# The beginning of a one-layer hybrid encoder: first projection weights as two loads, first activations in another order

### Which function is being tuned?

```python
def mixer_block(h, w_in, ...):                       # h = rms_norm(x, norm1_w), x has 512 prompt + 64 sample rows
    proj = h @ w_in                                   # (576, 1024) @ (1024, IN_COLS)
    aq, ak, av, bq, bk, bv, bglr, bog, cz, cxbc, cdt = jnp.split(proj, offsets, axis=-1)
    ...                                               # A: band attention on aq, ak, av
    gq, gk, gv = heads(bq), heads(bk), heads(bv)      # B: gated linear attention
    glog = jax.nn.log_sigmoid(bglr @ gla_w_gate_up + gla_b_gate) / GATE_TAU
    gla_s, go = chunked_scan(gla_block, gla_s0, (gq, gk, gv, glog))
    ...
    dt = jax.nn.softplus(cdt + dt_bias)               # C: conv on cxbc, then the state-space scan
    ssm_s, sy = chunked_scan(ssd_block, ssm_s0, (sx, dt, a, sb, sc))
    ...
    return concat(att, gla_out, ssm_out) @ w_out, ...

def reference(...):
    for xp in (x_prompt, x_sample):
        xp = xp + mixer_block(rms_norm(xp, norm1_w), ...)
        xp = xp + hier_moe(rms_norm(xp, norm2_w), ...)   # 16 experts, 2 picked per row
        y = rms_norm(xp, final_norm_w)
```

### What was edited?

Weights: the first group comes as two loads. The values, gate and dt columns (276 columns of 1024 rows) are queued behind the first two tiles and four of the nine parameter loads, under a semaphore of their own; then tiles 2 and 3, the query and key columns, and tile 4. The other five parameter loads are issued from ScalarE's queue. ScalarE: the scale of tile i follows the square of tile i+1 at the start, and of tile i itself from tile 2 on (before: two squares between). TensorE: after tiles 0 and 1 are turned, the natural product of tile i and the turning of tile i+2 alternate; the turned queries and keys come last. VectorE and ScalarE follow in that order, and the ring slot's last reader is now the second half of the keys.

```diff
--- before.py
+++ after.py
@@ -291,7 +291,7 @@
             return wring[:, :, :].rearrange("p s c -> p (s c)")[0:ROWS[i], i * D:(i + 1) * D]
 
         def w_done(g):
-            return sum(32 if k == G_B or k >= G_EXP else 16 for k in range(g % NSLOT, g + 1, NSLOT))
+            return sum(32 if k >= G_EXP else 16 for k in range(g % NSLOT, g + 1, NSLOT))
 
         def shared_in(g):
 
@@ -440,7 +440,8 @@
             pe.wait_ge(S("params_in"), 16 * 9)
             o = fill("par", 4)
             done(tr(o[:, 0:NPAR], prow[0:NPAR, :], ident[0:NPAR, 0:NPAR]), "par")
-            for i in range(NT):
+
+            def turn_x(i):
                 r = ROWS[i]
                 pe.wait_ge(S("x_normed"), i + 1)
                 for hf in range(2):
@@ -449,14 +450,8 @@
                         last = tr(o[:, k * r:k * r + r], x_in(i)[:, (4 * hf + k) * P:(4 * hf + k + 1) * P], ident[0:r, 0:r])
                     done(last, ("xT", i, hf))
 
-            pe.wait_ge(S("state_in"), 16 * HC)
-            o = fill("s0T", 4)
-            for j in range(2):
-                last = tr(o[:, j * PC:(j + 1) * PC], yt[0:PC, j * P:(j + 1) * P], ident[0:PC, 0:PC])
-            done(last, "s0T")
-            drained(pe, ("xT", NT - 1, 0))
-            drained(pe, ("xT", NT - 1, 1))
-
+            turn_x(0)
+            turn_x(1)
             def proj_T(w, c0, m, half, b):
 
                 for k in range(KD):
@@ -483,16 +478,26 @@
                 pe.wait_ge(S(f"w{g % NSLOT}_in"), w_done(g))
 
 
+            pe.wait_ge(S("values_in"), 32)
+            w = ring(G_B, B_W)
+            for i in range(NT):
+                fill(("bv", i), i % 2)
+                drained(pe, ("xT", i, 0))
+                drained(pe, ("xT", i, 1))
+                done(proj_nat(w, 2 * P, HB * DV + RANK + HC, i, i % 2), ("bv", i))
+                if i + 2 < NT:
+                    turn_x(i + 2)
+            pe.wait_ge(S("state_in"), 16 * HC)
+            o = fill("s0T", 4)
+            for j in range(2):
+                last = tr(o[:, j * PC:(j + 1) * PC], yt[0:PC, j * P:(j + 1) * P], ident[0:PC, 0:PC])
+            done(last, "s0T")
+
             landed(G_B)
-            w = ring(G_B, B_W)
             for j, nm in enumerate(("bq", "bk")):
                 for n, half in enumerate(HALVES):
                     fill((nm, n), 2 * j + n)
                     done(proj_T(w, j * P, P, half, 2 * j + n), (nm, n))
-            for i in range(NT):
-                fill(("bv", i), i % 2)
-                done(proj_nat(w, 2 * P, HB * DV + RANK + HC, i, i % 2), ("bv", i))
-
             def gla_gate():
                 for n in range(2):
                     o = fill(("lr", n), 2 + n)
@@ -1021,20 +1026,19 @@
                 sp.dma_start(dst, src).then_inc(S(sem), 16)
 
             rows = lambda a: a.rearrange("(k p) -> k p", p=P)
+            columns = lambda c, n: w_in[0, :, c:c + n].rearrange("(k p) c -> p k c", p=P)
             load(x_in(0), tile_x(0), "x0_in")
+            load(x_in(1), tile_x(1), "x1_in")
             load(prow[G1:G1 + 8, :], rows(norm1_w[0]), "params_in")
             load(prow[G2:G2 + 8, :], rows(norm2_w[0]), "params_in")
             load(prow[GCW:GCW + 16, :], conv_w[0].rearrange("t (j p) -> (t j) p", p=P), "params_in")
             load(prow[GCB:GCB + 4, :], rows(conv_b[0]), "params_in")
-            load(prow[GBG:GBG + 1, :], rows(b_gate[0]), "params_in")
-            load(prow[GGN:GGN + 1, 0:DV], gla_norm_w, "params_in")
-            load(prow[GGN:GGN + 1, DV:2 * DV], gla_norm_w, "params_in")
-            load(prow[GSN:GSN + 2, :], rows(ssm_norm_w[0]), "params_in")
-            load(prow[GCS:GCS + 12, :], state_conv[0, 0].rearrange("t (j p) -> (t j) p", p=P), "params_in")
-            for i in range(1, NT):
-                load(x_in(i), tile_x(i), f"x{i}_in")
-            for at, c, n in ((0, C_BQ, 512 + RANK), (512 + RANK, C_DT, HC)):
-                load(ring(G_B, B_W)[:, :, at:at + n], w_in[0, :, c:c + n].rearrange("(k p) c -> p k c", p=P), "w0_in")
+            load(ring(G_B, B_W)[:, :, 2 * P:512 + RANK], columns(C_BQ + 2 * P, 512 + RANK - 2 * P), "values_in")
+            load(ring(G_B, B_W)[:, :, 512 + RANK:512 + RANK + HC], columns(C_DT, HC), "values_in")
+            load(x_in(2), tile_x(2), "x2_in")
+            load(x_in(3), tile_x(3), "x3_in")
+            load(ring(G_B, B_W)[:, :, 0:2 * P], columns(C_BQ, 2 * P), "w0_in")
+            load(x_in(4), tile_x(4), "x4_in")
             load(rtab[:, :], rel_table[0], "table_in")
             bc = lambda a, r: a.broadcast_to([P, r])
             load(small[:, A_AL:A_AL + HC], bc(a_log, HC), "ssd_params_in")
@@ -1062,7 +1066,7 @@
             filled(sp, ("xT", NT - 1, 1))
             load(stage[:, :, 0:WA], cache_k[0, 0].rearrange("(c p) h d -> p c (h d)", p=P), "cached_k_in")
 
-            last_use = {G_B: ("bv", NT - 1), G_XBC: ("xbc", 3, 1), G_OG: ("ogz", NT - 1), G_Q: ("q", 7), G_K: ("k", 7),
+            last_use = {G_B: ("bk", 1), G_XBC: ("xbc", 3, 1), G_OG: ("ogz", NT - 1), G_Q: ("q", 7), G_K: ("k", 7),
                         G_V: ("v", NT - 1), G_WO0: ("wo", NT - 1, 0), G_WO1: ("wo", NT - 1, 1)}
             for g in (G_Q, G_K, G_V, G_WO0, G_WO1):
                 filled(sp, last_use[g - NSLOT])
@@ -1329,26 +1333,24 @@
                     act.wait_ge(S(sem), i)
                 a(dump, src, ACT.Square, accum_out=small[0:rows, A_SSQ + i:A_SSQ + i + 1]).then_inc(S(sem), 1)
 
-            full(act, "par")
-            free(a(par[:, 0:NPAR], bank[4][:, 0:NPAR], ACT.Copy), "par")
-            for i in range(NT + 2):
-                if i < NT:
-                    act.wait_ge(S(f"x{i}_in"), 16)
-                    squares(i, ROWS[i], x_in(i).rearrange("p (a b) -> p a b", a=2), mixT[0:ROWS[i], 0:2, 0:512], "norm1_sq")
-                if i >= 2:
-                    j = i - 2
-                    act.wait_ge(S("norm1_rms"), j + 1)
-                    a(x_in(j), x_in(j), ACT.Copy, scale=small[0:ROWS[j], A_RS + j:A_RS + j + 1]).then_inc(S("x_normed"), 1)
-            act.wait_ge(S("ssd_params_in"), 48)
-            a(small[:, A_NA:A_NA + HC], small[:, A_AL:A_AL + HC], ACT.Exp).then_inc(S("a_exp"), 1)
-            full(act, "s0T")
-            free(a(hst[:, 1, :, :], bank[4][:, 0:2 * PC].rearrange("p (j c) -> p j c", j=2), ACT.Copy), "s0T")
-
-            for n, half in enumerate(HALVES):
-                full(act, ("bq", n))
-                free(a(qB[:, half], bank[n][:, 0:HALF], ACT.Copy, scale=DK ** -0.5), ("bq", n))
-            act.wait_ge(S("zeroed"), 1)
-            for i in range(NT):
+            def param(dst, src):
+                act.dma_start(dst, src).then_inc(S("params_in"), 16)
+
+            param(prow[GBG:GBG + 1, :], b_gate[0].rearrange("(k p) -> k p", p=P))
+            param(prow[GGN:GGN + 1, 0:DV], gla_norm_w)
+            param(prow[GGN:GGN + 1, DV:2 * DV], gla_norm_w)
+            param(prow[GSN:GSN + 2, :], ssm_norm_w[0].rearrange("(k p) -> k p", p=P))
+            param(prow[GCS:GCS + 12, :], state_conv[0, 0].rearrange("t (j p) -> (t j) p", p=P))
+
+            def square_x(i):
+                act.wait_ge(S(f"x{i}_in"), 16)
+                squares(i, ROWS[i], x_in(i).rearrange("p (a b) -> p a b", a=2), mixT[0:ROWS[i], 0:2, 0:512], "norm1_sq")
+
+            def scale_x(i):
+                act.wait_ge(S("norm1_rms"), i + 1)
+                a(x_in(i), x_in(i), ACT.Copy, scale=small[0:ROWS[i], A_RS + i:A_RS + i + 1]).then_inc(S("x_normed"), 1)
+
+            def place_v(i):
                 r = ROWS[i]
                 o = full(act, ("bv", i))
                 if i == NT - 1:
@@ -1357,11 +1359,35 @@
                     a(lrn[0:r, i, :], o[r:2 * r, HB * DV - m:HB * DV + RANK - m], ACT.Copy)
                     a(bv[0:r, i, m:HB * DV], o[r:2 * r, 0:HB * DV - m], ACT.Copy)
                     free(a(bv[0:r, i, 0:m], o[0:r, 0:m], ACT.Copy), ("bv", i))
-                    continue
+                    return
                 a(dtw[0:r, 0, i * HC:(i + 1) * HC], o[0:r, HB * DV + RANK:HB * DV + RANK + HC], ACT.Copy)
                 a(lrn[0:r, i, :], o[0:r, HB * DV:HB * DV + RANK], ACT.Copy)
                 free(a(bv[0:r, i, :], o[0:r, 0:HB * DV], ACT.Copy), ("bv", i))
 
+            square_x(0)
+            full(act, "par")
+            free(a(par[:, 0:NPAR], bank[4][:, 0:NPAR], ACT.Copy), "par")
+            square_x(1)
+            scale_x(0)
+            scale_x(1)
+            square_x(2)
+            scale_x(2)
+            square_x(3)
+            scale_x(3)
+            act.wait_ge(S("zeroed"), 1)
+            place_v(0)
+            square_x(4)
+            scale_x(4)
+            for i in range(1, NT):
+                place_v(i)
+            act.wait_ge(S("ssd_params_in"), 48)
+            a(small[:, A_NA:A_NA + HC], small[:, A_AL:A_AL + HC], ACT.Exp).then_inc(S("a_exp"), 1)
+            full(act, "s0T")
+            free(a(hst[:, 1, :, :], bank[4][:, 0:2 * PC].rearrange("p (j c) -> p j c", j=2), ACT.Copy), "s0T")
+
```

(39 more changed lines are left out.)

### What does the profiler show before the change?

The page is one execution under the profiler, slowest core; times in us unless marked ns, Lnnn a source line. Parts: engine busy times, 40 slices in busy tenths (PEclk is TensorE's granted clock), DMA queues, the critical chain, the costliest instruction groups (busy, mean ns, idle before and its releaser), DMA issues.

```text
span 604.4 us, 8597 instructions
## 1 busy us (share of the span) xinstructions
PE 529.9 (88%) x3186; PEld 297.3 (49%) x3186; DVE 260.1 (43%) x751; ACT 164.4 (27%) x438; POOL 107.6 (18%) x144
## 2 busy tenths in 40 slices
PE   1999999989999999989999999973699999999820
PEld 1777774545777775434555555542333333333200
DVE  1701265757676763533556555336423222211004
ACT  5302244243222323123444343210111121112103
POOL 4000001314141322200000000001632212221213
PEclk9899999999999999989999999985599999999985
DMA  7851206003002102236545020769279999999738
GB/s 238 298 169 59 81 1 210 0 2 139 1 2 76 65 1 65 95 111 232 184 153 204 1 106 36 296 232 324 58 235 337 348 350 338 345 362 331 175 59 305
DMA packets 63999, 100.03 MB, mean 166 GB/s; under 512 B 10365, under 2 KB 43312, under 8 KB 63926
## 3 DMA queue, kind: packets, MB, share of 16 engines
q1 hardware_dynamic: 53962, 78.26, 37.1%
q0 software_dynamic: 4448, 13.39, 9.0%
q10 hardware_dynamic: 5548, 7.83, 3.6%
HBM read 85.01 MB, written 17.08 MB: 169 GB/s over the span
## 4 chain that ended last, share of the span: by engine, by line
PE 50%; DVE 4%; issue 4%; DMA 3%; ACT 1%; POOL 1%; DVEq 0%; SPq 0%; POOLq 0%
PE bank L941 14%; PE bank L843 9%; PE bank L962 7%; PE bank L575 3%; PE bank L788 2%; PE bank L807 2%; PE bank L925 2%; PE bank L771 2%; PE bank L865 2%; PE bank L827 1%; DMA weight_ring<-x_rows 1%; DMA x_rows<-expert_y,router_index 1%; PE bank L854 1%; DMA expert_x<-h_rows,router_index 1%; PE bank L948 1%
## 5 line engine op out<-in xcount | busy, mean ns | idle before, releaser
L941 PE MATMUL bank<-weight_ring,expert_xT 128*32 128x512 f32 x336 | 79.8, 600 | 0.0
L941 PE MATMUL bank<-gate_up,expert_xT 128*32 128x512 f32 x432 | 72.8, 610 | 1.3 <-ACT expert_xT L1582 0.6
L560 PE MATMUL bank<-hT,weight_ring 128*128 128x288 f32 x256 | 69.9, 410 | 0.0
L843 PE MATMUL bank<-weight_ring,mixT 128*128 128x512 f32 x128 | 60.0, 602 | 0.0
L1188 POOL TENSOR_TENSOR small<-small 128x1 f32<-128x1 f32 (+5 forms) x25 | 18.6, 752 | 198.8 <-DVE small L1656 198.8
L560 PEld LDWEIGHTS bank<-hT,weight_ring 128*128 128x128 f32 x256 | 47.0, 190 | 10.9 <-issue 0.5
L463 PE MATMUL bank<-hT,weight_ring 128*128 128x288 f32 x192 | 49.3, 418 | 1.2 <-ACT gla_v L1359 0.9
L962 PE MATMUL bank<-down,expert_hiddenT 128*32 128x512 f32 x288 | 43.6, 595 | 2.2 <-issue 1.8
L463 PEld LDWEIGHTS bank<-hT,weight_ring 128*128 128x128 f32 x192 | 37.2, 195 | 12.3 <-issue 1.9
L941 PEld LDWEIGHTS bank<-gate_up,expert_xT 128*32 128x32 f32 x432 | 20.2, 112 | 36.4 <-issue 35.6
L2125 DVE TENSOR_TENSOR expert_hidden<-bank,expert_silu 128x256 f32<-128x256 f32 x12 | 5.1, 425 | 73.8 <-ACT expert_silu L1569 73.8
(11 more groups left out here) (329 smaller groups left out, 824.3 us busy)
## 6 DMA issues: line engine op xcount, KB each, us to landing
down<-in_exp_w_down SPq DMA_DIRECT2D x12, 1024.0 KB, 11.7
weight_ring<-in_w_in SPq DMA_DIRECT2D x5, 2048.0 KB, 9.2
gate_up<-in_exp_w_gate SPq DMA_DIRECT2D x18, 512.0 KB, 10.1
gate_up<-in_exp_w_up SPq DMA_DIRECT2D x18, 512.0 KB, 10.3
weight_ring<-in_exp_w_gate SPq DMA_DIRECT2D x14, 512.0 KB, 8.8
weight_ring<-in_exp_w_up SPq DMA_DIRECT2D x14, 512.0 KB, 10.0
weight_ring<-in_w_out SPq DMA_DIRECT2D x2, 2048.0 KB, 8.2
down_ring<-in_exp_w_down SPq DMA_DIRECT2D x4, 1024.0 KB, 11.3
```

The costliest lines, as they stand in the source:

```text
L560: last = mm(o[:, 0:HALF], w[:, k, j * P:(j + 1) * P], hT[:, k, half], start=(k == 0), stop=(k == KD - 1))
L843: last = mm(bank[3][0:ROWS[i], 0:512], mixT[:, k, T0[i]:T0[i] + ROWS[i]], ring(G_WO0 + hf, 512)[:, k, :], start=(k == 0), stop=(k == KD - 1))
L941: last = mm(o[t, :], xgT[:, q % 2, k, t], w[:, k], start=(k == 0), stop=(k == KD - 1))
```

### How fast was the old version?

| | before |
|---|---|
| time, median of three | 605.67 us (605.45 to 607.72) |
| profiled execution, its own time | 606.17 us |
| its span | 604.4 us |
| TensorE matmul busy | 529.9 us (88%) |
| TensorE weight load busy | 297.3 us (49%) |
| VectorE, ScalarE, GpSimd busy | 260.1, 164.4, 107.6 us |
| mean granted TensorE clock, share of full | 0.953 |
| granted clock in 15-22, 22-24, 24-26, 26-56 us | 1.00, 0.55, 0.60, 1.00 |
| TensorE matmul busy in 10-15, 15-20, 20-22 us | 2.13, 4.74, 1.44 us |
| TensorE matmul busy in 56-116, 116-176, 176-236 us | 58.36, 54.23, 56.34 us |

### What did the forecast say?

TensorE was taken to set the pace. From a first product at about 13 us, 17.1, 15.5, 4.6, 2 and 0.7 us put the conv columns at about 53 us, 4 to 5 us earlier, giving 601.0 us (597.5 to 603.8).

### What happened to the run time?

Change in run time: -1.1%.

| | before | after |
|---|---|---|
| time, median of four | 606.69 us (605.45 to 607.91) | 599.29 us (597.6 to 599.99) |
| ratio after to before | | 0.9893, 95% interval 0.9865 to 0.992 |
| the profiled execution, its own time | 606.17 us | 599.47 us |
| its span | 604.4 us | 597.9 us |
| TensorE matmul busy | 529.9 us (88%) | 527.3 us (88%) |

The kernel became 1.1% faster. The following lines are the timeline of the kernel after, TensorE's part and four rows of ScalarE, 0 to 60 us (start, busy us, engine, line, operation, count, idle before). They answer to the earlier trace rows.

The account below looks back on a forecast made before the run.

Parts of the forecast that it names:

- nearly all of it reaches the end: Whole kernel: of the 4 to 5 us gained by the conv columns, nearly all should reach the end, TensorE staying over 90% busy.
- The warning that GpSimd's chain of the linear attention might eat some: Linear attention, after the conv columns: some gain may be lost where GpSimd's chain sets the pace; no size given.
- The start at about 13 us: TensorE's first natural product: predicted to start at about 13 us, not 22.
- the earlier first turning by 2 to 3 us: TensorE's first turning: 2 to 3 us earlier than 11.67 us, as tile 0's scale no longer waits for tile 2's square.
- The weights of the natural products, forecast for about 12 us: First weight load: half of the weights (1.1 MB) should be there by about 12 us.
- The sum for the start of the conv columns: TensorE's conv columns: predicted to start at about 53 us, against 57.37 us before, 4 to 5 us earlier.
- The turning of tiles 2 to 4 and of the state: TensorE before the conv columns: these turnings were put at about 4.6 us.
- the low clock was charged 2 us again: First dense products on TensorE: the same 2 us lost to the low clock as before (granted 0.55).
- the 17.1 + 2: TensorE before the conv columns: 17.1 us of natural products plus 2 us lost to the low clock.
- the other terms: Before the conv columns: 15.5 us of queries and keys, and perhaps 0.7 us of waits.
- The wait of 0.88 us: Start of the conv columns: the 0.88 us wait for the last values to leave their bank falls away.
- The way to slower: Natural products: gaps keep the clock near 0.55, adding 8 us or more, about 609 us; slower by over 0.5% had 0.06.

### Why was the prediction right?

The prediction was 601.0 us (597.5 to 603.8), faster with a chance of 0.75; measured were 599.29 us, 0.9893 of before (0.9865 to 0.992).

**The main cause.** In the old kernel no projection could start before all five row tiles had been normalised and turned (22.13 us), although TensorE was little used until then. The change lets it run the natural products (values, gate input and dt, one product per tile) of tiles 0 to 2 while tiles 2 to 4 are scaled and turned, so TensorE's product work starts at 13.41 us. What shows it: with everything changed except that all tiles are turned first, the first product started at 21.47 us, a fixed mark of TensorE's work (the gate input turned) stood at 64.42 us instead of 58.07 us, and the time was 1.0007 of the old kernel's (0.9985 to 1.0028). Up to the conv columns, the block of work behind these products, the changed kernel gained 7.12 us: 1.98 us by the earlier first turning, 2.40 us of idle time, and 2.74 us by which the same matmuls were busy for less time.

**It needs all three parts.** With the new orders but the weights loaded as before, TensorE waited 5.97 us for the weights, and the kernel took 1.0042 of the old time. With the new loads but the old orders, the first product started at 25.02 us, and it took 1.0043. With all of the change but ScalarE's old order (two squares ahead of the first scale) the mark was 3.73 us later and the time 603.71 us, against 599.66 us for the changed kernel measured beside it. Each part left out gives back half of the gain or more, so the parts can't be priced one by one and added up.

**That nearly all of it reaches the end** was right. The lead was 7.14 us at the mark (the gate input turned), 6.9 us at the first expert, 7.0 us at the last gate and up products, and 6.5 us at the end of the span. The warning that GpSimd's chain of the linear attention might eat some did not come true: TensorE's waits for it are 5.3 us in total in both profiles.

**The start at about 13 us** was right (13.41), as was the earlier first turning by 2 to 3 us (1.98, at the edge). What held it in the changed kernel: ScalarE, with the first square done, was idle for 2.05 us until the norm parameters had landed and been turned; their transpose on TensorE started at 7.00 us, where it started at 5.63 us in the old kernel. No run moves these parameters alone, so what they cost is not measured. The weights of the natural products, forecast for about 12 us, were there at 9 to 10 us and held nothing up.

**The size was underestimated.** The sum for the start of the conv columns comes to 52.9 us (called 53), and they began at about 50.25 us. Two terms were too large. The turning of tiles 2 to 4 and of the state was put at 4.6 us. That is what the same work took in the old kernel, 3.41 + 0.43 + 0.46 + 0.34 = 4.64 us:

```profile
16.92 3.41 PE L449 MATMUL bank<-ident,att_v 128*128 128x128 f32 x16
20.42 0.43 PE L449 MATMUL bank<-ident,x_last_tile 64*128 64x64 f32 x4
21.11 0.46 PE L449 MATMUL bank<-ident,x_last_tile 64*128 64x64 f32 x4 [0.27 <-DVE hT L1669]
21.46 0.34 PE L455 MATMUL bank<-ident,ssd_tmp 64*128 64x64 f32 x2
```

Part of these ran at the lower speed: a 128x128 transpose has a median of 421 ns there and of 272 ns once TensorE runs at full speed. Between products, at full speed, the eight transposes of a tile took 1.04 us, and all these turnings 1.04 + 1.04 + 0.71 + 0.33 = 3.12 us. And the low clock was charged 2 us again, where only the first product was slower, 4.64 against 3.89 us, 0.75 us. Taken from one block's start to the next, so that overlapping ends are not counted twice, the turnings took 2.7 us of the 4.6, and the natural products 18.0 us of the 17.1 + 2. That is 3.0 us less; the first product started 0.4 us later than forecast, and the other terms were right to 0.1 us. The balance is the error in the stage, 2.65 us.

**The wait of 0.88 us** for values to leave their bank was said to fall away. It did not; it moved. The last natural product and the first queries share bank 0, so the queries now wait 0.62 us for ScalarE to empty it, and the conv columns no longer wait.

**The way to slower** was a clock that stays low because of pauses between turnings and products. There were no such pauses: TensorE was idle for 0.64 us between 9.69 and 50.25 us. The mechanism itself is real in this kernel: with the orders changed but the weights loaded as before, the granted clock fell to 0.50 during the pause of 5.97 us and stayed there for the first 4.4 us of the products, of which the first took 6.16 us. The Trainium skill, "TensorE: Matmul & The Clock Gate", Part 1 (The HAM clock gate), has TensorE at 1.2 GHz by default and after idle time, and at 2.4 GHz after sustained work; by that rule the traces agree, at either level, for the start of the program and for this pause. For the fall in the old kernel, told next, idle time is no full account: in the 3.20 us ahead of it TensorE paused for 0.83 us in all, in short pauses.

**What the clock gave.** The old kernel's clock fell to 0.50 between 22.2 and 25.6 us, just as its products began; TensorE had been busy 2.37 of the 3.20 us before that. The 64 matmuls of queries and keys took 17.45 us; in the changed kernel they take two thirds of 23.52 us, 15.7 us. That is 1.8 us of the 2.74 us by which the same matmuls were busy for less time. In the old kernel with useless turnings in the pauses they took 15.79 us, without the fall. So this term seems to come from keeping TensorE busy, as a by-product of the interleaving; it rests on one profile of each kernel. It is not the main cause: it is 1.8 of 7.12 us, and in the two kernels without the interleaving in which queries and keys ran at full speed there was next to nothing to show for it. With the pauses filled the products started 1.4 us later, the gate input was turned 0.3 us earlier than in the old kernel, and the time was 607.7 us; with the new loads alone (queries and keys in 15.76 us) it was turned 1.2 us later. Turning all tiles first brought no such fall either, but there TensorE ran at the lower speed from 9.6 us until into its first products, which took 16.68 us instead of 15.04.

**Left open:** how far the medians, which are a few microseconds apart from single spans, depend on falls of the clock that come in one execution and not in another, as at 129 us in a second profile of the changed kernel. How often the old kernel's fall at 22 us comes is not known: it has one profile. With the orders alone and with the loads alone the medians were 3.2 us over the old kernel's, of which the mark accounts for 1.1 and 1.2 us.

### What carries over to other kernels?

When an engine waits at the start for a chain of small steps on several tiles, look for real work that needs only the first tiles, and bring that work's operand forward in the DMA queue; the consumer's order, its operand and the producer's order have to be changed together: here the first two each cost time alone (1.0042 and 1.0043 of the old time). Price short TensorE work at the start with durations from a warm stretch if it will run between products. And when an order changes, ask of each bank wait whether it vanishes or only moves to another reader of the same bank.

### What was not expected of the hardware?

The granted clock that the profile prints for the first 15 to 19 us is 1.00, but the durations there are those of the lower level (1.2 GHz, where full speed is 2.4): a 128x128 transpose 421 ns against 272 ns later, and a weight load for a natural product 332 ns against 190 ns. The change to the faster durations came at about 18.8 us in the old kernel, 14.9 us in the changed one and during the turnings, before 13.14 us, in its second profile. So at the start the durations should be read and not the clock column.

Short pauses between turnings, together 0.83 us of the 3.20 us ahead of it, preceded a fall to half speed in the old kernel; no long wait did. Short falls also came far from any start, from 128.9, 135.9 and 137.3 us, in one profile each of three kernels (the changed one, the old one with useless turnings, the one with the orders alone), and at these places not in the others. DMA traffic during the fall, at 402 GB/s, was no different from the runs without a fall (409 GB/s in the changed kernel). And a load of 1.1 MB ahead in the queue landed 5.7 us after its issue, where the load of 2.1 MB took 12.1 us behind all tiles; two things differ there, the size and the place in the queue, and no run separates them.
